# Hybrid encoder step: the last residual is added in the result's place by accumulating transfers

## What was changed

The output stage stores `h` into the result tensors instead of the scratch tensor. The down stage fetches no `h` any more. It only multiplies each tile by factor and gain, and GpSimd then issues a transfer that adds the tile onto the rows that lie in the result. Tiles 1 and 2 of the order `finals` are multiplied by ScalarE and GpSimd, the other seven by VectorE (before: three by ScalarE and GpSimd, three by VectorE in one operation, and three by VectorE in two). The stores by SyncE and their waits are gone.

```diff
@@ output_programs: sync
-                sp.dma_start(hres[(t - 1) * P:t * P], h[:, (t - 1) % 2]).then_inc(h_out[(t - 1) % 2], 16)
+                sp.dma_start(rows(y_p, y_s, t - 1), h[:, (t - 1) % 2]).then_inc(h_out[(t - 1) % 2], 16)
...
@@ down_programs
+    NORMALIZED = (0, 3, 4, 5, 6, 7, 8)
...
@@ sync
-        for i in range(6):
-            residual_in(i)
-        for i in (0, 1, 2, 3, 4, 6, 5, 7, 8):
-            t = finals[i]
-            finished(i)
-            if i + 6 < TILES:
-                residual_in(i + 6)
-            sp.dma_start(rows(y_p, y_s, t), acc[t]).then_inc(y_out, 16)
         sp.wait_ge(y_out, 16 * TILES)
...
@@ scalar
-                if k < ODD_TILE:
-                    scale((1, 2, 4)[k - 1])
+                if k < 3:
+                    scale(k)
...
@@ gpsimd
-        def residual(i):
+        def onto_residual(i):
             t = finals[i]
-            pool.wait_ge(*((weighed, SCALED + (1, 2, 4).index(i) + 1) if t >= 4 else (n_done, (0, 3, 5).index(i) + 1)))
-            pool.wait_ge(h_in[i], H_IN[i] + 16)
-            for c in (left, right):
-                op = nc.gpsimd.tensor_tensor(acc[t][:, c], acc[t][:, c], hb[i][:, c], ALU.add)
-            op.then_inc(y_done, 1)
+            if i == 0:
+                pool.wait_ge(h_out[0], 16 * 5)
+                pool.wait_ge(h_out[1], 16 * 4)
+            pool.wait_ge(*((weighed, SCALED + i) if i in (1, 2) else (n_done, NORMALIZED.index(i) + 1)))
+            nc.gpsimd.dma_start(rows(y_p, y_s, t), acc[t], accum_op=ALU.add).then_inc(y_out, 16)
...
-        for k in range(3):
-            rescale(2 * k)
-            rescale(2 * k + 1)
-            weigh((1, 2, 4)[k])
-            residual(2 * k)
-            if k < 2:
-                residual(2 * k + 1)
-        rescale(6)
-        rescale(7)
-        residual(5)
-        rescale(8)
+        rescale(0)
+        rescale(1)
+        weigh(1)
+        onto_residual(0)
+        onto_residual(1)
+        rescale(2)
+        rescale(3)
+        weigh(2)
+        onto_residual(2)
+        onto_residual(3)
+        for i in (4, 5, 6, 7, 8):
+            rescale(i)
+            if i >= 5:
+                onto_residual(i - 1)
+        onto_residual(8)
...
@@ vector
-                if d == LAST_STEP and k >= 1 and i == (2 if k == 1 else 4):
-                    normalize((0, 3, 5)[k - 1])
+                if d == LAST_STEP and (k, i) in ((1, 2), (2, 4)):
+                    normalize((0, 3)[k - 1])
...
                 if d == LAST_STEP:
-                    weigh(6)
-                    scaled_residual(6)
+                    normalize(4)
                 add_odd(u, d, 0)
...
                 if d == LAST_STEP:
-                    weigh(7)
+                    normalize(5)
                 add_odd(u, d, 1)
...
-        weigh(8)
-        scaled_residual(7)
-        scaled_residual(8)
+        for i in (6, 7, 8):
+            normalize(i)
```

More of the change, by code:

```diff
@@ L152, in hybrid_layer_kernel @@
     mix = nc.dram_tensor("mix_scratch", [TOK, D], F32, kind="Internal").ap()
-    hres = nc.dram_tensor("h_scratch", [TOK, D], F32, kind="Internal").ap()
     f_d = nc.dram_tensor("f_scratch", [STEPS, P, ROW], F32, kind="Internal").ap()
@@ L217, in hybrid_layer_kernel @@
             room = Room(nc, stage, under)
-            output = output_programs(nc, wide, narrow, a, x_p, x_s, rows, w_up, sem, ident, mix, hres, room, half)
+            output = output_programs(nc, wide, narrow, a, x_p, x_s, rows, w_up, sem, ident, mix, y_p, y_s, room, half)
             up = up_programs(nc, wide, paired, w_up, sem, ident, room, f_d)
-            down = down_programs(nc, wide, paired, a, rows, w_down, sem, room, half, f_d, hres, y_p, y_s)
+            down = down_programs(nc, wide, paired, a, rows, w_down, sem, room, half, f_d, y_p, y_s)
             with nc.Block() as blk:
@@ L2134, in __init__ @@
         self.gain = at("fn_gain", 0, [P, D])
-        self.hb = [at(f"fn_h{i}", o, [P, D]) for i, o in enumerate((4096, 8192, 12288, 28672, 32768, 36864))]
-        self.weighed = at("fn_weighed", 16384, [P, D])
         self.dump = at("fn_dump", 24576, [P, D])
@@ L2202, in split_lo, with output_programs @@
                                      ALU.subtract).then_inc(self.lo_done, 1)
-def output_programs(nc, wide, narrow, a, x_p, x_s, rows, w_up, sem, ident, mix, hres, room, half):
+def output_programs(nc, wide, narrow, a, x_p, x_s, rows, w_up, sem, ident, mix, y_p, y_s, room, half):
     w, mx, mT, x, h, g1, g2, junk, st = (room.under, room.stage, room.mT, room.x, room.h, room.g1, room.g2, room.junk,
@@ L2246, in sync @@
                 sp.wait_ge(h_done, t)
-                sp.dma_start(hres[(t - 1) * P:t * P], h[:, (t - 1) % 2]).then_inc(h_out[(t - 1) % 2], 16)
+                sp.dma_start(rows(y_p, y_s, t - 1), h[:, (t - 1) % 2]).then_inc(h_out[(t - 1) % 2], 16)
         sp.wait_ge(h_done, TILES)
-        sp.dma_start(hres[PT * P:TOK], h[:, PT % 2]).then_inc(h_out[PT % 2], 16)
+        sp.dma_start(rows(y_p, y_s, PT), h[:, PT % 2]).then_inc(h_out[PT % 2], 16)
     def rows_hi(act, t):
@@ L2813, in down_units, with down_programs @@
     return units, products, sums
-def down_programs(nc, wide, paired, a, rows, w_down, sem, room, half, f_d, hres, y_p, y_s):
+def down_programs(nc, wide, paired, a, rows, w_down, sem, room, half, f_d, y_p, y_s):
     units, products, sums_before = down_units()
@@ L2837, in down_programs @@
     mark = up_marks()
-    gain, hb, squares, st = room.gain, room.hb, room.dump, room.fn_st
+    gain, squares, st = room.gain, room.dump, room.fn_st
     gain_in = sem("ob_gain_in")
-    h_in, H_IN = [sem(f"ob_{n}") for n in ("x_in0", "x_in1", "m_in0", "m_in1", "h_out0", "h_out1")], (80, 64, 80, 64, 80, 64)
     sq_done, ms_done, rs_done = (sem(f"ob_{n}") for n in ("sq", "ms", "rs"))
     NORMS = 2 * TILES
-    n_done, y_done = sem("fn_n"), sem("fn_y")
-    y_out, z_done = sem("fn_y_out"), sem("fn_z")
+    n_done, y_out = sem("fn_n"), sem("fn_y_out")
     finals = [0, 4, 5, 1, 6, 2, 7, 3, PT]
+    NORMALIZED = (0, 3, 4, 5, 6, 7, 8)
     split_at = lambda d, w: COMB * d + SPLIT_ORDER.index(w) + 1
@@ L2910, in sync @@
                 odd_rows_in(sp, d + 1)
-        def finished(i):
-            sp.wait_ge(*((y_done, i + 1) if i < 6 else (z_done, i - 5)))
-        def residual_in(i):
-            t = finals[i]
[L2917 to L2922, removed]
         sp.wait_ge(dn_done, products[place[LAST_STEP, 0]])
         sp.dma_start(gain[:], broadcast_row(a["g_post_ffn"])).then_inc(gain_in, 16)
-        for i in range(6):
-            residual_in(i)
-        for i in (0, 1, 2, 3, 4, 6, 5, 7, 8):
-            t = finals[i]
-            finished(i)
-            if i + 6 < TILES:
-                residual_in(i + 6)
-            sp.dma_start(rows(y_p, y_s, t), acc[t]).then_inc(y_out, 16)
         sp.wait_ge(y_out, 16 * TILES)
@@ L3082, in weigh @@
                 pool.wait_ge(gain_in, 48)
-            pool.wait_ge(scaled, SCALED + (1, 2, 4).index(i) + 1)
+            pool.wait_ge(scaled, SCALED + i)
             for c in (left, right):
@@ L3159, in normalize @@
                                            ALU.mult, ALU.mult).then_inc(n_done, 1)
[L3161 to L3177, removed]
         def beside(u, d, k):
```

## The program it belongs to

```python
h = x + rms_norm(mix, g_post_mix)
f = rms_norm(h, g_pre_ffn) @ w_up
f = jnp.square(jax.nn.relu(f)) @ w_down
y = h + rms_norm(f, g_post_ffn)     # rms_norm(v, g) = v * (mean(v*v) + 1e-6)**-0.5 * g
```

## Where the time went without the edit

| what | us |
|---|---|
| timed runs, median | 1499.89 |
| timed runs, lowest and highest | 1499.57, 1502.96 |
| span of the profiled execution | 1496.5 |
| TensorE busy | 1434.4 (96%) |
| VectorE busy | 1005.3 (67%) |
| GpSimd busy | 806.9 (54%) |
| ScalarE busy | 753.0 (50%) |

### Profiler output for the unedited kernel

The page is one execution under the profiler, slowest core; times in us unless marked ns, Lnnn a source line. Parts: engine busy times, 40 slices in busy tenths (PEclk is TensorE's granted clock), DMA queues, the critical chain, the costliest instruction groups (busy, mean ns, idle before and its releaser), DMA issues.

```text
span 1496.5 us, 23333 instructions
## 1 busy us (share of the span) xinstructions
PE 1434.4 (96%) x7796; PEld 1182.6 (79%) x7796; DVE 1005.3 (67%) x1900; ACT 753.0 (50%) x1550; POOL 806.9 (54%) x685
## 2 busy tenths in 40 slices
PE   6998899999999899999999999999999999999995
PEld 6986687878777678878878888888887888888874
DVE  5368577777886665523568656666669777777787
ACT  5467477777577788723353433433353333233232
POOL 3310456666652343012465645654668977877888
PEclk9999899999999999999999999999999999999998
DMA  7310312111107452134323343343365444444344
GB/s 232 84 27 21 102 38 67 43 48 52 53 25 170 110 154 49 43 113 137 124 71 111 138 165 111 141 162 124 141 237 185 166 154 152 141 142 164 99 159 168
DMA packets 123886, 172.99 MB, mean 116 GB/s; under 512 B 46424, under 2 KB 95992, under 8 KB 121592
## 3 DMA queue, kind: packets, MB, share of 16 engines
q1 hardware_dynamic: 119840, 140.02, 30.2%
q10 hardware_dynamic: 3928, 31.48, 5.1%
HBM read 119.59 MB, written 51.88 MB: 115 GB/s over the span
## 4 chain that ended last, share of the span: by engine, by line
PE 62%; DVE 4%; POOL 3%; issue 2%; ACT 2%; POOLq 0%; DVEq 0%; ACTq 0%
PE wide L389 10%; PE wide L390 10%; PE wide L391 10%; PE paired L389 8%; PE paired L390 8%; PE paired L391 8%; PE paired L2008 2%; PE wide L1979 2%; PE paired L1990 2%; POOL acc L3076 1%; POOL acc L3085 1%; DVE qT L1857 0%; DVE ob_mT_lo L2392 0%; PE paired L2304 0%; PE paired L1965 0%
## 5 line engine op out<-in xcount | busy, mean ns | idle before, releaser
L2201 POOL TENSOR_TENSOR wu_lo<-raw_u,wu_hi 128x512 fp32r<-128x512 f32 x64 | 97.0, 1528 | 148.0 <-ACT wu_hi L2196 147.9
L389 PE MATMUL paired<-w_hi,aT_hi 128*128 128x512 f32 x320 | 132.1, 413 | 1.4 <-PEq L424 1.4
L391 PE MATMUL paired<-w_hi,aT_lo 128*128 128x512 f32 x320 | 126.4, 395 | 0.0
L390 PE MATMUL paired<-w_lo,aT_hi 128*128 128x512 f32 x320 | 126.0, 394 | 0.0
L374 POOL TENSOR_TENSOR w_lo<-stage,w_hi 128x512 fp32r<-128x512 f32 (+1 forms) x50 | 64.4, 1304 | 99.5 <-ACT w_hi L369 99.5
L3115 DVE TENSOR_TENSOR acc<-wide,acc 128x512 f32<-128x512 f32 x116 | 79.4, 687 | 45.4 <-PE wide L391 45.2
L1070 ACT ACTIVATE spare<-scores,sl_key 128x768 bf16<-128x768 f32 (+2 forms) x96 | 100.1, 1042 | 10.5 <-DVE sl_key L1176 3.8
L2201 POOL TENSOR_TENSOR wu_lo<-w_sum,wu_hi 128x512 fp32r<-128x512 f32 x60 | 96.5, 1640 | 0.0
L389 PE MATMUL paired<-aT_hi,wu_hi 128*128 128x512 f32 x240 | 95.0, 396 | 1.5 <-DVE acc L3115 1.2
L390 PE MATMUL paired<-aT_lo,wu_hi 128*128 128x512 f32 x240 | 93.6, 390 | 0.0
L391 PE MATMUL paired<-aT_hi,wu_lo 128*128 128x512 f32 x240 | 93.5, 390 | 0.0
(11 more groups left out here) (399 smaller groups left out, 4681.8 us busy)
## 6 DMA issues: line engine op xcount, KB each, us to landing
f_scratch<-f_out ACTq DMA_DIRECT2D x15, 1984.0 KB, 6.1
w_all<-f_scratch SPq DMA_DIRECT2D x32, 896.0 KB, 4.8
raw_u<-in_w_up SPq DMA_DIRECT2D x16, 1024.0 KB, 5.3
raw_d<-in_w_down SPq DMA_DIRECT2D x16, 1024.0 KB, 6.8
stage<-in_w_in SPq DMA_DIRECT2D x32, 256.0 KB, 3.3
stage<-mix_scratch SPq DMA_DIRECT2D x9, 512.0 KB, 4.1
h_scratch<-ob_h SPq DMA_DIRECT2D x9, 512.0 KB, 2.9
fn_h<-h_scratch SPq DMA_DIRECT2D x9, 512.0 KB, 7.8
```

The source lines that it names most:

```text
L389: nc.tensor.matmul(out, lhs[0], rhs[0], start=first, stop=False, skip_group_check=onto)
L390: nc.tensor.matmul(out, lhs[0], rhs[1], start=False, stop=False, skip_group_check=onto)
L391: return nc.tensor.matmul(out, lhs[1], rhs[0], start=False, stop=last, skip_group_check=onto)
L2201: self.nc.gpsimd.tensor_tensor(self.room.wu[1][:, s], self.source(i), self.room.wu[0][:, s].bitcast(F32), ALU.subtract).then_inc(self.lo_d ...
```

## Expected

TensorE was taken to bound the kernel to 1479.9 us, leaving 16.6 us to shrink. Last multiplication at 1485.2, then issue, landing and queueing to about 1490 to 1492.6; predicted 1494.4 us, range 1489.5 to 1503.

## Measured

The edit hardly moved the run time (+0.22%).

The changed kernel took 1505.55 us as the median of 22 runs, the kernel before 1502.34 in 22 runs beside them. The ratio is 1.0022, with a 95% interval of 1.0014 to 1.0031, that is 2 to 5 us more. One run of each 22 took over twice as long (4375 and 3618 us) and is left out of the ratio. The forecast was 5.5 us less.

A forecast was written before the change was run, and what follows sets the result against it.

The forecast's parts named there:

- the landing: At the output transfers: an accumulation also reads the result, so up to twice a plain store's 3.2 us, 6.4.
- what held VectorE back: After TensorE's last product: last adds and VectorE's factor wait on GpSimd's 3.34 us residual add; 8.3 us won without it.
- The sum: From TensorE's last product at 1479.9 to the last multiplication's end: both ways about 1484.5, with GpSimd's alternation 1485.2.
- the way over the squares: In the last tile: add 0.7, squares (1.06) and factor about 3.3, then the last multiplication; end at about 1484.5.
- GpSimd's alternation: Near the end GpSimd switches between small factors and issuing transfers, which may add 0.7 us before the last multiplication's end.
- Its latest end: The late edge of the forecast end of about 1490 to 1492.6 us, counted from 1485.2.
- some queueing: At the end of the kernel: the last three transfers queue somewhat; no separate size given.
- The other side: Accumulating transfers run serially at 6.4 us or more, or hold GpSimd: about 1512 us; chance of slower 0.25.
- the forecast's largest sum: For one adding transfer: up to 6.4 us to land, with about 1 us of GpSimd's time to issue it.

## Looking back

### Why the prediction was wrong

**The cause.** GpSimd's adding transfers brought the loss, and by the timelines the larger part of it is that GpSimd stood still. It stopped ahead of three of its nine issues, for 4.73, 3.04 and 3.72 us, each time until the transfer just before had landed. Behind the second stop stood the factor of the last tile, so the last multiplication ended 8.5 us after TensorE's last product. The third stop held the last transfer until 3.0 us after that multiplication, and then the transfer took 7.4 us to land. From the last product to the end it came to 19.3 us, where it was 16.6 before, and the kernel became slower by 0.22%. With the adding taken out and nothing else changed, the stretch was 10.4 us and the time 0.51% below before: the last multiplication came 3.4 us sooner, its transfer was issued 1.9 us closer behind it, and the landing took 3.6 us less.

**Right: what held VectorE back.** The forecast said that GpSimd's additions of the residual, 3.34 us each, kept VectorE from the last adds, and that without them the last multiplication would end 5.3 us after the last product in place of 13.6. With SyncE's plain stores it ended after 5.1. The sum holds a slip: by its own terms (0.7 for the add, 3.3 for squares and factor, 1.28 for the multiplication) the way over the squares ends at 1485.2 and not at 1484.5, so with the 0.7 for GpSimd's alternation it comes to 6.0 us after the last product. With GpSimd issuing and more room for its transfers 5.7 were measured. That half of the change was worth what was forecast: with those stores, which leave the residual out, the whole kernel took 0.71% less than before.

**Wrong: GpSimd's waits were put at nearly nothing.** The forecast gave 0.7 us to GpSimd's alternation of small factors and issues and about 1 us to an issue, and let the last transfer start right behind the last multiplication. Its latest end was 12.7 us after the last product. Measured were 19.3, 6.6 more. The last multiplication came 3.2 us later than the forecast's 5.3, and the last transfer was issued 3.0 us after it; these two waits, both behind stops of GpSimd, are 6.2 of the 6.6 us.

**Not seen: the stops come from the room for descriptors.** The kernel gives 1024 bytes of each partition to the descriptors of GpSimd's transfers, the entries that describe a transfer to the DMA engines. With 2048 bytes the first two stops vanished, and the last multiplication ended at 5.7 us; with 2368 the last stop moved from the eighth transfer to the ninth. In both kernels this one stop still held the last transfer, until 2.9 and 4.8 us after the last multiplication, and the stretch was 18.2 and 16.5 us (ratios 1.0005 and 0.9988, neither clear of 1). With no stop at all an estimate from these runs is 12 to 14 us, which would be faster than before by some 3 to 4 us (5.5 in the forecast); this was not run. Why the kernel with 1024 bytes stopped at the seventh transfer and again at the eighth stays open.

**Sized near its upper end: the landing.** The forecast doubled a single store's 3.2 us to at most 6.4 for the reading of the result, with 1 us for the issue ahead of it, and "some queueing". Adding transfers issued 2.0 us or more behind the one before landed 5.3 to 5.9 us after their issues began. The last one took 7.4, as much as the forecast's largest sum. It was issued 0.6 us behind the eighth, which the stop had released only then, and each keeps the DMA engines for 3.2 us (1.3 without the adding).

**The other side.** The forecast named transfers that run one after the other at 6.4 us or more, or hold GpSimd until they are through, as the strongest way to a slower kernel, and put it at about 1512 us. They did hold GpSimd, at three of the nine issues; they did not take 6.4 us each. The chance of 0.25 was too low for a transfer whose price no row showed.

**What settles the place of the loss.** With only the last three tiles put back to the old way, fetched residual, VectorE, SyncE's store, and six tiles still sent by adding transfers, the stretch was 11.0 us and the kernel took 0.49% less time than before (ratio 0.9951, 0.9931 to 0.9971). One stop of 4.72 us was still in that kernel, ahead of the fourth transfer. So six adding transfers that had landed before the last multiplication was done did not undo the gain; the loss comes with those that end the kernel.

### What to carry to other kernels

A transfer that adds spares an engine's addition and the fetch of the residual, but here it kept the DMA engines for more than twice the time of a plain one, landed 2.4 us later, and made GpSimd stand still. Use it for tiles that are done well before the end, and finish the last ones with an engine and a plain store. Before transfers are given to GpSimd, look at the room for descriptors, count how many fit, and look in the trace for issues behind an idle time that no engine explains. Keep short operations that others wait for ahead of GpSimd's issues in its program. A forecast needs the time at which the last transfer can be issued as much as the time that it takes to land.

### What the runs showed of the hardware

- An adding transfer of 512 KB from on-chip memory to device memory: 3.2 us of the 16 engines, 5.4 us to landing (7.4 and 7.5 for the two that the changed kernel issued directly behind another), 0.9 us of GpSimd to issue. A plain one from the same queue: 1.3, 3.0 and 0.6. A plain one by SyncE: 2.6 to landing and 0.33 to issue. The Trainium skill, "Collectives: The Full Stack", in its section on the bandwidth ceiling, says of collectives that ReduceScatter runs at half the rate of the copying AllGather, because its adding needs two source reads, each with a descriptor, on the same ring of descriptors. This case's traces of another kind of adding transfer agree in direction: the ratio is 3.2 to 1.3, about 2.4.
- The Trainium skill, "DMA: Bandwidth & Descriptors", gives in the anatomy of GpSimd's transfers 2.0 us plus the bytes over 436,000 for one; worked out for 512 KB that is an estimate of 3.2 us. The plain transfers here took 3.0; the formula does not hold for the adding ones, which took 5.4.
- GpSimd's stops: each of the six ahead of adding transfers (4.73, 3.04 and 3.72 us with 1024 bytes, 3.59 with 2048, 5.27 with 2368, and 4.72 with the last three tiles put back) ended 0.2 to 0.3 us after the transfer issued just before had landed. The profile calls this time "issue".
- Room for descriptors: the first stop came at the fourth adding transfer with 1024 bytes, at the eighth with 2048 and at the ninth with 2368. Counted from the first transfer on, one takes between 263 bytes (2368 / 9) and 293 (2048 / 7), an estimate. Room is not given back as each transfer lands: with 2048 bytes the fourth had landed at 1475.4, 6.4 us after its issue, and the eighth stopped from 1486.6 on all the same. Why the changed kernel stopped at the seventh and again at the eighth transfer, one right after the other, is not explained by this count and stays open.
